# The short block of layer 0 goes from fourth to third place, and its products are written in place

## What was changed

`PARTIAL` becomes `(2, 6, 7)`. The tokens of block 3 are shifted so that the eight slots without rows now lie in block 2; core 0 has its second set of such slots in block 7 instead of 6, while the other cores keep theirs in 6. The token copies of a partial block are multiplied by an input `alive` (0 for slots without rows, else 1), and the products are written over u in every block. The waits of `dot` and of `turn` that guarded `accB` go. The table `BETWEEN` is made anew: all stages are the same and in much the same order, many of them a few steps earlier or later. One constant more is loaded, and masks, positions and the order of the output follow the new slots on the host.

```diff
-FIRST_SLOT = [Q0, Q0 + 32, Q0 + 64, Q0 + 96, T - 64, T - 32]
-PARTIAL = (3, 6)
+FIRST_SLOT = [Q0, Q0 + 32, Q0 + 64, FIRST_OWN + Q0 - TB, T - 64, T - 32]
+PARTIAL = (2, 6, 7)
...
 BETWEEN = {
     "pe": {
...
-        38: [("values", 7)], 39: [("first_queries", 2, 0), ("first_queries", 2, 1), ("turn_out", 6)],
-        40: [("turn_first_queries", 2)], 41: [("turn_out", 7)], 46: [("route", 2)], 47: [("mix", 3)],
-        48: [("scores", 9)], 50: [("turn_exps0", 8)], 53: [("values", 8)], 57: [("scores", 10)],
...
+        38: [("values", 7)], 39: [("first_queries", 2, 0), ("first_queries", 2, 1)],
+        40: [("turn_out", 6), ("turn_first_queries", 2), ("turn_out", 7)], 44: [("route", 2), ("mix", 3)],
+        45: [("scores", 9)], 46: [("turn_exps0", 8)], 51: [("values", 8)], 54: [("scores", 10)],
...
-        products = accB[:].rearrange("p a b -> p (a b)")
...
-                if kind == "halo" and n == 1:
-                    pe.wait_ge(dot_done, last_gather(PARTIAL[0]))
...
+                if m == PARTIAL[0]:
+                    act.wait_ge(consts_loaded, 160)
                 for quad, cols in zip(QUAD, QCOLS):
-                    last = act.activation(xrep[QUAD[quarter], m % 2, cols], x[quad, m], ACT.Copy)
+                    last = act.activation(xrep[QUAD[quarter], m % 2, cols], x[quad, m], ACT.Copy,
+                                          scale=alive[quad, m:m + 1] if m in PARTIAL else 1.0)
...
                 u = ring[s % RING][:, 0:D]
                 dve.wait_ge(got[s % RING], 16 * (s // RING + 1))
-                if m in PARTIAL:
-                    dve.wait_ge(dot_done, s)
-                    if k == 0:
-                        dve.wait_ge(mid_tok_out, 2)
-                        if m > A_BLOCKS:
-                            dve.wait_ge(k_raw_ready, 2)
-                    u_times_x = products
-                else:
-                    u_times_x = u
-                dve.scalar_tensor_tensor(out=u_times_x, in0=u, scalar=1.0, in1=xrep[:, b], op0=ALU.mult, op1=ALU.mult,
+                dve.scalar_tensor_tensor(out=u, in0=u, scalar=1.0, in1=xrep[:, b], op0=ALU.mult, op1=ALU.mult,
                                          accum_out=h[:, b, k:k + 1]).then_inc(dot_done, 1)
...
-        gone = row_slots >= FIRST_OWN - 3 * TB
-        offsets[gone, 3] = DEPTH * NK * NK
-        offsets[gone if first else row_slots < 2 * TB - OWN, 6] = DEPTH * NK * NK
-        mine["offsets"] = np.tile(offsets, (QUARTERS, 1))
+        alive = np.ones((TB, BLOCKS), np.float32)
+        alive[row_slots >= FIRST_OWN - 3 * TB, 2] = 0.0
+        if first:
+            alive[row_slots >= FIRST_OWN - 3 * TB, 7] = 0.0
+        else:
+            alive[row_slots < 2 * TB - OWN, 6] = 0.0
+        offsets[alive == 0.0] = DEPTH * NK * NK
+        mine["offsets"], mine["alive"] = np.tile(offsets, (QUARTERS, 1)), np.tile(alive, (QUARTERS, 1))
```

More of the change, by code:

```diff
@@ L78 @@
[L78 to L94, removed]
@@ L101 @@
-        211: [("route_queries", 3, 0), ("route_queries", 3, 1)], 213: [("turn_route_queries", 3)],
-        214: [("route", 7)],
+        0: [("scores", 4), ("turn_exps0", 3), ("values", 3)], 6: [("turn_out", 2)],
+        7: [("turn_out", 3), ("mix", 1), ("turn_exps0", 4)], 9: [("turn_first", 1)],
+        11: [("scores", 5), ("values", 4)], 13: [("first_queries", 1, 0), ("first_queries", 1, 1), ("turn_exps0", 5)],
+        15: [("values", 5)], 16: [("turn_first_queries", 1)], 17: [("route", 1)],
@@ new lines @@
+        56: [("turn_first", 3), ("turn_exps0", 9)], 58: [("first_queries", 3, 0), ("first_queries", 3, 1)],
+        62: [("values", 9)], 63: [("turn_first_queries", 3)], 66: [("turn_out", 8), ("turn_out", 9)],
+        68: [("scores", 11)], 69: [("mix", 4), ("turn_exps0", 10)], 70: [("values", 10)], 73: [("route", 3)],
+        74: [("turn_exps0", 11)], 79: [("values", 11), ("turn_first", 4)],
+        80: [("first_queries", 4, 0), ("first_queries", 4, 1), ("turn_out", 10)], 81: [("turn_out", 11)],
@@ new lines @@
+        82: [("mix", 5)], 90: [("turn", 0)], 91: [("keys_values", 0)], 92: [("queries", 0, 0)],
+        93: [("queries", 0, 1)],
+        94: [("turn_first", 5), ("turn_keys", 0), ("turn_queries", 0), ("first_queries", 5, 0), ("first_queries", 5, 1)],
+        96: [("window_scores", 0)], 97: [("turn_exps", 0)], 99: [("window_values", 0)],
+        101: [("turn_output", 0), ("output", 0, 0), ("output", 0, 1)], 104: [("queries", 1, 0)],
+        106: [("queries", 1, 1)], 108: [("turn", 1)],
+        109: [("route_queries", 0, 0), ("route_queries", 0, 1), ("turn_route_queries", 0)], 111: [("route", 4)],
@@ new lines @@
+        117: [("turn_queries", 1)], 131: [("turn", 2), ("keys_values", 1), ("window_scores", 1)],
+        135: [("turn_exps", 1)], 137: [("window_values", 1), ("turn_output", 1)],
+        139: [("output", 1, 0), ("output", 1, 1), ("turn_keys", 1)], 142: [("turn", 3)],
+        144: [("route_queries", 1, 0), ("route_queries", 1, 1)], 145: [("turn_route_queries", 1)],
+        146: [("route", 5)], 159: [("turn", 4)], 160: [("keys_values", 2)],
+        162: [("queries", 2, 0), ("queries", 2, 1), ("turn_keys", 2)],
@@ new lines @@
+        164: [("turn_queries", 2), ("window_scores", 2)], 168: [("turn_exps", 2)], 169: [("window_values", 2)],
+        170: [("turn_output", 2)], 171: [("output", 2, 0), ("output", 2, 1)], 176: [("turn", 5)],
+        178: [("route_queries", 2, 0), ("route_queries", 2, 1), ("turn_route_queries", 2), ("route", 6)],
+        195: [("turn", 6), ("keys_values", 3), ("queries", 3, 0), ("queries", 3, 1), ("turn_keys", 3)],
+        197: [("turn_queries", 3)], 200: [("window_scores", 3)], 202: [("turn_exps", 3)], 203: [("window_values", 3)],
@@ L103 @@
+        204: [("turn_output", 3), ("output", 3, 0), ("output", 3, 1)], 209: [("turn", 7)],
+        210: [("route_queries", 3, 0), ("route_queries", 3, 1)], 211: [("turn_route_queries", 3)],
+        213: [("route", 7)],
     },
     "act": {
[L105 to L107 removed]
@@ L126 @@
[L126 to L139, removed]
-        182: [("repeat_tokens", 6, 2)], 185: [("route_exp", 6, 0)], 188: [("repeat_tokens", 6, 3)],
-        192: [("root", 6), ("route_exp", 6, 1)], 193: [("offer", 3)], 194: [("copy_turned", 6)],
@@ L142 @@
-        195: [("keys_twice", 3)], 197: [("copy_queries", 3), ("keys_raw", 3)], 202: [("window", 3)],
-        204: [("copy_exps", 3)], 207: [("copy_output", 3)], 209: [("root", 7)], 211: [("copy_turned", 7)],
-        212: [("repeat_tokens", 7, 0)], 213: [("copy_route_queries", 3)],
-        214: [("route_queries", 3), ("repeat_tokens", 7, 1)], 215: [("route", 7)],
-        218: [("route_exp", 7, 0), ("repeat_tokens", 7, 2)], 220: [("repeat_tokens", 7, 3)], 223: [("root", 8)],
-        228: [("route_exp", 7, 1)],
+        1: [("copy_exps0", 3), ("take", 3)], 4: [("head_root", 1)],
@@ new lines @@
+        7: [("copy_out", 2), ("copy_out", 3), ("exps", 4)], 9: [("root_first", 1), ("route_exp", 0, 1)],
+        12: [("copy_exps0", 4)], 13: [("take", 4), ("copy_first", 1)], 14: [("exps", 5)], 15: [("copy_exps0", 5)],
+        16: [("join_first_queries", 1)], 17: [("take", 5), ("copy_first_queries", 1), ("repeat_tokens", 1, 0)],
+        19: [("head_root", 2), ("route", 1)], 20: [("repeat_tokens", 1, 1)], 23: [("route_exp", 1, 0)],
+        24: [("copy_out", 4)], 26: [("repeat_tokens", 1, 2)], 27: [("copy_out", 5), ("exps", 6)],
@@ new lines @@
+        28: [("repeat_tokens", 1, 3), ("copy_exps0", 6)], 32: [("take", 6), ("exps", 7)],
+        38: [("root_first", 2), ("copy_exps0", 7)],
+        39: [("route_exp", 1, 1), ("copy_first", 2), ("take", 7), ("head_root", 3)], 40: [("join_first_queries", 2)],
+        41: [("copy_out", 6), ("copy_out", 7)], 42: [("copy_first_queries", 2), ("exps", 8)], 44: [("route", 2)],
+        48: [("root_first", 3), ("repeat_tokens", 2, 0)], 52: [("copy_exps0", 8), ("route_exp", 2, 0), ("take", 8)],
+        53: [("exps", 9)], 55: [("repeat_tokens", 2, 1)], 56: [("repeat_tokens", 2, 2)],
@@ new lines @@
+        57: [("copy_first", 3), ("copy_exps0", 9)], 60: [("join_first_queries", 3), ("repeat_tokens", 2, 3)],
+        62: [("route_exp", 2, 1)], 63: [("take", 9), ("copy_first_queries", 3)], 64: [("head_root", 4)],
+        66: [("exps", 10), ("copy_out", 8)], 69: [("copy_out", 9)], 71: [("copy_exps0", 10)],
+        72: [("take", 10), ("exps", 11)], 76: [("root_first", 4)], 78: [("copy_exps0", 11), ("route", 3)],
+        79: [("repeat_tokens", 3, 0), ("take", 11), ("repeat_tokens", 3, 1), ("copy_first", 4)],
@@ new lines @@
+        81: [("head_root", 5), ("route_exp", 3, 0), ("join_first_queries", 4), ("copy_out", 10)],
+        82: [("fade", 0), ("copy_out", 11)], 85: [("repeat_tokens", 3, 2)], 86: [("root_first", 5)],
+        90: [("root", 0)], 91: [("copy_turned", 0)],
+        95: [("keys_twice", 0), ("copy_queries", 0), ("copy_first", 5), ("repeat_tokens", 3, 3), ("route_exp", 3, 1), ("keys_raw", 0), ("join_first_queries", 5)],
```

(97 more changed lines are left out.)

53 lines of the change are left out of this document (7 added, 46 removed).

## The program it belongs to

```python
def peer(x, w_query, sub_keys, u_emb, v_emb):
    ...
        u = u_emb[eidx]
        hval = jax.nn.gelu(jnp.einsum('thkd,td->thk', u, xb, preferred_element_type=jnp.float32), approximate=False)
        w = (g * hval).astype(xb.dtype)
        return jnp.einsum('thk,thkd->td', w, v_emb[eidx])
...
def reference(...):
    ...
        x = layer_norm(DN_ALPHA * x + mix, ln1_g[i], ln1_b[i])
        x = layer_norm(DN_ALPHA * x + peer(x, pk_w_query[i], pk_sub_keys[i], pk_u[i], pk_v[i]), ln2_g[i], ln2_b[i])
```

## Where the time went without the edit

| | before |
|---|---|
| time, median of 3 (us) | 994.74 (989.75 to 995.18) |
| profiled execution (us) | 993.27 |
| its span, slowest core (core 5) | 991.5 |
| spans of the 8 cores | 975.4 to 991.5 |
| busy us on core 5: TensorE, VectorE, ScalarE, GpSimd | 567.5, 638.4, 448.9, 297.7 |
| bytes of the gather queue | 251.68 MB of 295.30 MB |
| chain of waits: share on the gathers | 32% |

### One profiled run, no edit

One profiled execution on the slowest core, in us unless ns is written; L12 is line 12 of the kernel. 1 busy time (PEld: TensorE's weight loads), 2 busy tenths in 40 slices (PEclk: granted clock), 3 DMA queues, 4 the chain that ended last, 5 costly groups with the idle time before them and its releaser, 6 DMA issues.

```text
span 991.5 us, 15393 instructions; the slowest of 8 cores (975.4 to 991.5 us)
## 1 busy us (share of the span) xinstructions
PE 567.5 (57%) x5546; PEld 281.3 (28%) x5546; DVE 638.4 (64%) x1742; ACT 448.9 (45%) x1121; POOL 297.7 (30%) x263
## 2 busy tenths in 40 slices
PE   8899984565464466442655544653566367533332
PEld 7788751221221122111422202310232023200000
DVE  3666227857875877545755678477675886696344
ACT  3775335745663654633333533462345345452222
POOL 0000002433343433322133443333433344334330
PEclk9899996775786576657756755685758565755555
DMA  8556537999999999999999899999999989789995
GB/s 221 185 192 198 184 120 245 307 339 344 331 332 340 339 338 320 323 317 340 330 332 322 268 323 340 339 330 339 331 334 333 342 284 317 248 281 334 339 344 188
DMA packets 49772, 295.30 MB, mean 298 GB/s; under 512 B 8216, under 2 KB 9760, under 8 KB 18720
## 3 DMA queue, kind: packets, MB, share of 16 engines
q0 software_dynamic: 36864, 251.68, 75.7%
q1 hardware_dynamic: 12832, 42.63, 13.6%
HBM read 310.54 MB, written 0.52 MB: 314 GB/s over the span
## 4 chain that ended last, share of the span: by engine, by line
DMA 34%; PE 23%; DVE 20%; ACT 12%; issue 8%; another core or an unknown queue 1%; POOL 1%; SPq 0%; POOLq 0%; DVEq 0%; ACTq 0%
DMA ring<-in_pk_uv,ew_eidx 32%; PE accA L837 6%; DVE ring L1540 5%; DVE accB L1540 2%; DMA da_w<-in_da_w 2%; ACT ew_gelu L1244 2%; ACT L1244 2%; PE cb L980 2%; PE cb L716 2%; ACT ew_diag L1248 1%; ACT ew_xrep L1234 1%; PE accA L613 1%; PE cb L676 1%; PE cb L995 1%
## 5 line engine op out<-in xcount | busy, mean ns | idle before, releaser
L575 POOL DMA_INDIRECT ring<-in_pk_uv,ew_eidx x256 | 296.9, 1160 | 669.6 <-PE accA L837 458.3
L837 PE MATMUL accA<-ring,ew_diag 128*32 128x256 f32 x2048 | 237.2, 553 | 347.1 <-ACT ew_diag L1248 339.0
L1540 DVE SCALAR_TENSOR_TENSOR ring<-ring,ew_xrep 128x1024 f32<-128x1024 f32 x192 | 232.5, 1223 | 150.6 <-DMA ring<-in_pk_uv,ew_eidx 149.3
L1244 ACT ACTIVATE ew_gelu<-sel,ew_h 128x32 f32<-128x32 f32 x256 | 81.8, 319 | 335.0 <-DVE ring L1540 243.5
L837 PEld LDWEIGHTS accA<-ring,ew_diag 128*32 128x32 f32 x2048 | 54.1, 131 | 500.1 <-ACT ew_diag L1248 443.0
L1540 DVE SCALAR_TENSOR_TENSOR accB<-ring,ew_xrep 128x1024 f32<-128x1024 f32 x64 | 78.8, 1232 | 45.5 <-DMA ring<-in_pk_uv,ew_eidx 43.7
L1248 ACT ACTIVATE ew_diag<-ew_gelu,ew_gates 128x32 f32<-128x32 f32 x256 | 82.3, 321 | 9.2
L1234 ACT ACTIVATE ew_xrep<-ew_x 32x256 f32<-32x256 f32 x128 | 52.8, 413 | 3.5 <-issue 1.8
L1548 DVE TENSOR_TENSOR da_whl<-da_w,da_whl 128x1024 fp32r<-128x1024 f32 x24 | 29.3, 1220 | 23.3 <-ACT da_whl L1072 23.3
L1244 ACT ACT_TABLE_LOAD x32 | 41.1, 1283 | 0.6
L1072 ACT ACTIVATE da_whl<-da_w 128x1024 fp32r<-128x1024 f32 x24 | 25.5, 1061 | 21.3 <-DMA da_w<-in_da_w 21.0
(11 more groups left out here) (267 smaller groups left out, 1024.6 us busy)
## 6 DMA issues: line engine op xcount, KB each, us to landing
da_w<-in_da_w SPq DMA_DIRECT2D x24, 512.0 KB, 4.6
ew_sw_w<-in_sw_w SPq DMA_DIRECT2D x8, 640.0 KB
da_wo<-in_da_w_o SPq DMA_DIRECT2D x8, 512.0 KB, 5.6
ring<-in_pk_uv,ew_eidx POOLq DMA_INDIRECT x256
ew_wo<-in_sw_w_o SPq DMA_DIRECT2D x8, 512.0 KB
ew_wq<-in_pk_wq SPq DMA_DIRECT2D x8, 512.0 KB
ew_wq<-in_pk_wq SPq DMA_DIRECT2D x1, 3072.0 KB, 10.6
da_x_stage<-in_x_t SPq DMA_DIRECT2D x4, 512.0 KB, 9.7
```

What stands on the lines that cost most here:

```text
L575: pool.indirect_dma_start(out=ring[s % RING], out_offset=None, in_=a["pk_uv"], in_offset=bass.IndirectOffsetOnAxis(ap=eidx[:, m % 2, k:k + ...
L837: pe.matmul(accA[quad, m % 2, 0:W], diag[:, s % 4], ring[s % RING][:, D:][:, cols], start=(k == 0), stop=(k == STEPS - 1)).then_inc(pv_don ...
L1244: act.activation(spread[:, s % 4], sel[:], ACT.Gelu, scale=h[:, m % 2, at]).then_inc(gelu_done, 1)
L1540: dve.scalar_tensor_tensor(out=u_times_x, in0=u, scalar=1.0, in1=xrep[:, b], op0=ALU.mult, op1=ALU.mult, accum_out=h[:, b, k:k + 1]).then_ ...
```

## A guess before measuring

The prediction took the gathers to bound the kernel behind its start: 7 us won in block 3, less 2 to 3 us lost in block 2, a net gain of 4 to 5 us, hence 990 us, between 981 and 999.

## Measured

New time over old: 1.0131, so slower.

The changed kernel takes 1006.69 us (median; 1000.99 to 1024.42) against 993.81 us for the kernel before (987.92 to 1004.07), ratio 1.0131 with a 95% interval of 1.0115 to 1.0146. It is slower by about 13 us. The ratio leaves out executions in which the cores of a die ran at a lower clock, for the changed kernel 5 of 20 (1011.63 to 1024.42 us).

What follows compares the result with a forecast made beforehand.

Steps and rivals of the forecast that it cites:

- The gathers set the pace and their bytes stay: Behind the start, gathers bound the kernel (DMA busy 0.99 at 337 GB/s); the 251.68 MB total stays, so only queue idling counts.
- The short block in fourth place lost 7 us: Layer 0's short block, from 496.4 us: 3.6 and 3.3 us lost, together 7; block 3, now full, should lose none.
- the same two windows: 40 us inside layer 0's short block where the rate falls to 276 and 281 GB/s, against 337.
- In third place the short block would lose 2 to 3 us: Block 2, now short, was to lose 2 to 3 of the 7 us again; net gain 4 to 5 us.
- the stretch from 390 us: Where the short block now falls: rate 324, DMA at 0.99, VectorE with 53 us of work in 90.
- the window from 560 to 580 us: A window that lost in the kernel before; VectorE's 78% in block 2 was called no less than there.
- The products in place change little: Products over u: 1224 ns against 1233 over 64 steps, 0.6 us of VectorE, mostly off the path.
- the way to the other side: Stages bunched in shorter block 2, block 3's expert choice late, loss there doubled: 1002 us; slower by over 0.5%: 0.21.
- Core 0 would win and not matter: Core 0's last block is short, so it wins more, but at 984.9 us it does not end last; core 5 does, 991.5.

## Looking back

### Why the prediction was wrong

The main cause of the measured 13 us: the DMA engines, which carry the kernel's pace, idle longer, since ring slots come free later. A gathered row keeps one of six slots until TensorE has summed it with the diagonal of weights that ScalarE makes, and TensorE does its work in the order of the table. A block is 32 such steps. 8.2 of the 13 us are in blocks 5 and 6, where the new table puts the long matmul stages of an attention (values and projection) close together and ahead of sums that are ready: sum 205 starts 10.7 us after its diagonal instead of 3.0, and TensorE is busy with its own work for 10.2 of them. With the old table from step 159 on, these blocks took 189.0 us again, as in the kernel before, instead of 197.2, and the ratio fell from 1.0131 to 1.0061; moving only eight such entries of TensorE in the kernel before made these blocks 9.4 us longer (ratio 1.0056). The other 5.2 us are in blocks 2 and 3, where two causes act and do not add. With the old table, a short block in third place saves 8.5 us less than it did in fourth; with the short block left in fourth place, the new table alone costs 5.9 us there.

Point by point:

- *The gathers set the pace and their bytes stay; only idle time of the queue can be won or lost.* Right: 251.68 MB in both kernels, and DMA idle time summed over all steps from the first gather on (median core) rose from 40.6 to 55.0 us, close to the added 13.
- *The short block in fourth place lost 7 us, and block 3, once full, would lose none.* Partly right, but the 7 us were too many. They came from the fall of the rate to 276 and 281 GB/s; the DMA share of the same two windows, 0.88 and 0.94, leaves only 3.6 us idle. With the old table and the short block third, idle time over gathers 104 to 127 fell from 3.9 to 1.3 us (2.6 us won, not 7). With the new table it stayed at 4.6, and with the new table alone it was 6.9.
- *In third place the short block would lose 2 to 3 us, for a net gain of 4 to 5.* Here a term of the sum was mis-sized, and it turned the sign. With the old table, idle time over gathers 72 to 103 grew from 2.7 to 13.9 us, and blocks 2 and 3 together took 8.5 us more. Making the third block full again cost 11.6 us rather than the 25 of its bytes, so a short block is worth about half there (the intervals leave 7 to 16 us). I had read the stretch from 390 us as bound by the queue, since the DMA share was 0.99, and judged the room by VectorE's 59%, which a quarter less time makes 78%. That is a little below the 81% of the window from 560 to 580 us and not "no less", and the window before it had lost as much at 63%, so this share did not tell where time is lost. No engine's busy share is the limit there: the same steps had the same busy times with 0.97 and with 0.78 of DMA share, in 51 and in 47 us. Chains from one engine to the next (ScalarE 7.46 us behind two attention stages of TensorE, 5.98 before, and VectorE behind the same) were just hidden by full gathers. This chain is one that the trace shows; that such chains make up all of the loss is argued and not shown. Later in the block, loads of layer 1's weights fill the queue too: they took 0.40 of the DMA time in 22 us in which only one gather was issued, and gathers issued earlier took the other 0.60.
- *The products in place change little.* Right: alone they gave 1.0006 (0.9971 to 1.0041).
- *The new table* had no term of its own; it appeared only in the way to the other side, as stages bunched in block 2, for 1002 us. This step failed as well: the table should have been a term. Alone, with the short block left in fourth place, it gave 1.0105, with 5.8 us in blocks 5 and 6, 5.9 in blocks 2 and 3 and 3.5 in block 0. The bunching was right in kind, but it was by no means only beside the moved block. The term was readable from the two tables: the projection moves from behind step 207 to behind 204 on TensorE, so that the sums of 205 to 207 come after it, with six slots in the ring.
- *Core 0 would win and not matter.* It did not matter, but it did not win either: 992.2 us against 984.9. Its last block is short and took 82.4 us instead of 100.7, but block 6, now full, took 113.0 instead of 91.6, and blocks 2 and 3 lost as on the others. With the old table in the changed kernel it did win: core 0 took 974.6 us (median), against 982.2 for the kernel before on the same chip.

What stays open: which entries of the new table cost the 5.9 us in blocks 2 and 3 was not isolated by a run. The records point the same way as in blocks 5 and 6: the delays of the sums of steps 64 to 127 behind their diagonals add up to 95.9 us with the new table alone, against 48.5 in the kernel before. With the old table and the short block third they add up to 47.8 us, so the loss by the place is not of this kind. The two losses do not add: the early part of the new table wins back part of what the place costs (227.4 us for blocks 2 and 3 after, 230.7 with the old table), most of it as less idle time over gathers 72 to 103 (4.8 against 13.9 us); why is not shown.

### What to carry to other kernels

Where a hand-made order of stages feeds a ring of buffers, list for each engine that works in order the long stages that stand ahead of the work that frees a slot, and count how many slots are full and ready by then. Keep enough of the freeing work between two long stages. Here four of six slots stood behind one projection, and the moved entries made two blocks 9.4 us longer together (8.2 in the changed kernel). An engine that holds the ring up can look busy all the while, so idle time alone does not find it: measure from the moment an operand is ready to the start of its use. A DMA share near 1 says that the queue is full now, not that it would be the limit with fewer bytes (here the share fell to 0.78 and the steps took 47 us instead of 51); before moving a lighter piece of work into a stretch, look for other transfers and for waits between engines that the full one hides. Change a schedule and a placement in separate runs.

### What was not expected of the hardware

Nothing new of a unit itself. The size of the effect was a surprise: eight matmul stages moved by one to three steps, no instruction added, made blocks 5 and 6 together 9.4 us longer (198.4 against 189.0), and the kernel's ratio 1.0056 (1.0008 to 1.0104).
